# Gates through tanh instead of sigmoid, and the rounding of the next gate weights split around it

**Trace summary.** How to read it: one execution, slowest core, us unless ns; L and a number is a source line. 1 busy time by engine, 2 the same in 40 slices (tenths; PEclk the granted TensorE clock), 3 DMA queues, 4 the chain that set the end, 5 groups by cost and what they waited for, 6 DMA issues and landing times.

```text
span 980.1 us, 19855 instructions
## 1 busy us (share of the span) xinstructions
PE 867.9 (89%) x7522; PEld 624.4 (64%) x7522; DVE 462.0 (47%) x955; ACT 320.6 (33%) x527; POOL 247.4 (25%) x381
## 2 busy tenths in 40 slices
PE   1799969998999998998999999957999969999953
PEld 0398858865777776777666677744777635555521
DVE  3643852002254535574131489575546543455418
ACT  1432302113343534243021222172444441344314
POOL 2177810000010000000000020004556635565440
PEclk9999979799999998999999997958999999999977
DMA  9977563732060312043010251099999999999762
GB/s 310 404 236 275 226 232 147 268 118 96 22 114 17 112 49 97 1 174 115 13 66 21 94 228 44 23 389 403 407 408 408 407 409 407 408 403 408 294 225 107
DMA packets 65240, 210.30 MB, mean 215 GB/s; under 512 B 8166, under 2 KB 8556, under 8 KB 62124
## 3 DMA queue, kind: packets, MB, share of 16 engines
q1 hardware_dynamic: 51536, 175.55, 46.8%
q0 software_dynamic: 9888, 29.16, 8.9%
q10 hardware_dynamic: 3772, 5.00, 1.6%
HBM read 189.71 MB, written 19.98 MB: 214 GB/s over the span
## 4 chain that ended last, share of the span: by engine, by line
PE 62%; DMA 12%; DVE 10%; SPq 5%; ACT 4%; POOL 3%; issue 3%; ACTq 0%; DVEq 0%; POOLq 0%
PE ps L1733 26%; PE ps L1985 10%; PE ps L1650 6%; PE ps L1969 5%; SPq L657 4%; DMA staged<-in_w_up 3%; DMA staged<-in_w_down 3%; PE ps L1719 3%; DMA ring<-in_w_mod 2%; PE ps L1844 2%; PE ps L1787 1%; DVE R_x L1258 1%; POOL R_x L732 1%; PE ps L2012 1%; POOL R_x L731 1%
## 5 line engine op out<-in xcount | busy, mean ns | idle before, releaser
L1985 PE MATMUL ps<-expert_w,R_p 128*32 128x256 f32 x3072 | 179.0, 384 | 16.6 <-DVE R_p L1544 16.0
L1985 PEld LDWEIGHTS ps<-expert_w,R_p 128*32 128x32 f32 x3072 | 104.9, 111 | 82.6 <-DVE R_p L1544 18.3
L1733 PE MATMUL ps<-w_hi,uT_hi 128*128 128x512 f32 x320 | 136.0, 425 | 8.2 <-ACT R_x L983 5.1
L1733 PE MATMUL ps<-w_lo,uT_hi 128*128 128x512 f32 x320 | 129.0, 403 | 0.0
L1213 DVE TENSOR_TENSOR w_lo<-ring,w_hi 128x1024 fp32r<-128x1024 f32 x52 | 66.2, 1301 | 126.5 <-ACT w_hi L886 124.4
L1044 ACT COPY expert_w<-staged 128x1024 f32 (+1 forms) x87 | 86.9, 1045 | 21.3 <-PE ps L1985 9.2
L1969 PE MATMUL ps<-expert_w,R_p 128*32 128x256 f32 x1536 | 92.0, 379 | 0.7 <-ACT R_p L1077 0.7
L1564 DVE COPY expert_w<-staged 128x1024 f32 x105 | 69.5, 696 | 47.7 <-PE ps L1985 18.9
L1733 PEld LDWEIGHTS ps<-w_hi,uT_hi 128*128 128x128 f32 x320 | 62.1, 194 | 25.7 <-ACT R_x L983 6.3
L1969 PEld LDWEIGHTS ps<-expert_w,R_p 128*32 128x32 f32 x1536 | 52.6, 110 | 31.2 <-DVE small L1598 1.1
L1733 PEld LDWEIGHTS ps<-w_lo,uT_hi 128*128 128x128 f32 x320 | 62.1, 194 | 14.8
(11 more groups left out here) (348 smaller groups left out, 1385.4 us busy)
## 6 DMA issues: line engine op xcount, KB each, us to landing
staged<-in_w_up SPq DMA_DIRECT2D x128, 512.0 KB
staged<-in_w_down SPq DMA_DIRECT2D x64, 512.0 KB
ring<-in_w_in SPq DMA_DIRECT2D x11, 2048.0 KB, 9.1
R_d<-in_w_mod SPq DMA_DIRECT2D x13, 1024.0 KB, 6.2
ring<-in_w_mod SPq DMA_DIRECT2D x8, 1024.0 KB, 20.6
y_slots<-R_s ACTq DMA_DIRECT2D x1, 4608.0 KB, 18.8
ring<-in_w_out SPq DMA_DIRECT2D x2, 2048.0 KB, 7.7
R_p<-in_w_mod SPq DMA_DIRECT2D x3, 1024.0 KB, 6.6
```

Source lines behind the costliest of these rows:

```text
L1733: i = mm(out, parts(k)[a][:, tok(j)], w[b][:, k], start=(k == 0 and a + b == 0), stop=(k == KD - 1 and b == 1))
L1985: m = mm(ps[SUB * g:SUB * (g + 1), i, 0:256], xT[i][:, SUB * k:SUB * (k + 1)], expert_w[:, k, 256 * g:256 * (g + 1)], start=(k == 0), stop ...
```

**Timings so far.**

| | us |
|---|---|
| median of 3 runs | 981.28 |
| the three runs | 979.21, 981.95, 981.28 |
| span of the profiled execution | 980.1 |
| TensorE matmul busy | 867.9 (89%) |
| VectorE busy | 462.0 (47%) |
| ScalarE busy | 320.6 (33%) |

**Computes.**

```python
z = u @ w_in
zq, zk, zv, zo, zif, zf, zp, zg = jnp.split(z, IN_SPLITS, axis=-1)
...
hn = ((h - mu) * lax.rsqrt(var + LN_EPS)).reshape(Bn, T, A_W) * ln_a_g
y_a = (hn * jax.nn.sigmoid(zo)) @ w_pa
...
ga, gb, gc = jnp.split(jax.nn.sigmoid(zg), N_BRANCH, axis=-1)
out = (ga * y_a + gb * y_f + gc * y_p) @ w_out
```

**Change tried.** Both sigmoids become Tanh of half the argument, and where the gate was a factor the product is now (tanh + 1) times the other factor, twice what it was. The factor of two is taken out in the variance ahead of the heads' scale (times 4), and in the copies out of the transposes of the merged rows (times 0.5). At the steps that round the next chunk, two pieces are rounded ahead of the Tanh and two behind it.

```diff
             def merge_gate(s):
                 if s in next_chunk:
-                    round_chunk(next_chunk[s])
+                    loaded(act, next_chunk[s])
+                    for q in range(2):
+                        round_piece(next_chunk[s], q)
                 take(act, ("G", s))
                 if s >= 2:
                     was_read(act, ("Y", s - 2))
-                release(nc.scalar.activation(gate_sb[:, s % 2], bank(0), ACT.Sigmoid), ("G", s))
+                release(nc.scalar.activation(gate_sb[:, s % 2], bank(0), ACT.Tanh, scale=0.5), ("G", s))
+                if s in next_chunk:
+                    for q in range(2, 4):
+                        round_piece(next_chunk[s], q)
...
-                release(nc.scalar.activation(o_sig, bank(j % 2), ACT.Sigmoid), ("o", j))
+                release(nc.scalar.activation(o_tanh, bank(j % 2), ACT.Tanh, scale=0.5), ("o", j))
...
-                    nc.scalar.copy(mT_parts(d)[0][:, seg(s)], bank(gbank(name))[:, 0:SEG[s][1]]).then_inc(S["mT_hi_ready"], 1)
+                    nc.scalar.mul(mT_parts(d)[0][:, seg(s)], bank(gbank(name))[:, 0:SEG[s][1]], 0.5).then_inc(S["mT_hi_ready"], 1)
...
-                release(tt(dst if b == 1 else gated, gate_sb[:, s % 2], bank(1), ALU.mult), ("Y", s))
+                release(stt(dst if b == 1 else gated, gate_sb[:, s % 2], 1.0, bank(1), ALU.add, ALU.mult), ("Y", s))
...
-            ts(rstd[:, 0:20], hmv[:, :, 1], EPS, None, ALU.add).then_inc(S["hvar_ready"], 1)
+            ts(rstd[:, 0:20], hmv[:, :, 1], 4.0, 4.0 * EPS, ALU.mult, ALU.add).then_inc(S["hvar_ready"], 1)
...
-                i = tt(hj, hj, o_sig, ALU.mult)
+                i = stt(hj, o_tanh, 1.0, hj, ALU.add, ALU.mult)
...
-                    release(tt(lo[:, seg(s)], bank(gbank(name))[:, 0:SEG[s][1]], hi[:, seg(s)].bitcast(F32), ALU.subtract), name)
+                    release(stt(lo[:, seg(s)], bank(gbank(name))[:, 0:SEG[s][1]], 0.5, hi[:, seg(s)].bitcast(F32), ALU.mult, ALU.subtract), name)
```

More of the change, by code:

```diff
@@ L445, in backbone @@
         change, pair_word, pair_cmp = (numer_flat[:, i * (LAST + 1):(i + 1) * (LAST + 1)] for i in range(3))
-        o_sig = decays[:, :, :].rearrange("p h d -> p (h d)")
+        o_tanh = decays[:, :, :].rearrange("p h d -> p (h d)")
         groups = ["b0", "b1", "b2", "b3", "p4", "p5", "p6", "p7", "p45", "p67"]
```

**Estimate beforehand.** TensorE's matmuls were taken to make up the merge steps' chain. Waits of 5.1 us and up to 4.8 us of clock give at most 9.9 us; 8.5 us expected: 981.28 - 8.5 = 972.8 us, between 969.5 and 977.5.

**Effect.** New time over old: 0.993, so faster.

With the change the kernel takes 974.94 us (median of 10 runs, 970.53 to 978.22); beside it, in 10 runs, the kernel before took 981.52 us. The ratio is 0.993 with a 95% interval of 0.9909 to 0.9952, so the change is worth 6.6 us, and between 4.7 and 8.9 us by the interval. The profiled execution took 974.25 us, its span is 972.4 us, 7.7 us shorter than that of before.

The account below looks back on a forecast made before the run.

Parts of the forecast that it names:

- both waits vanish: Steps 4 and 14: TensorE's 2.1 and 3.0 us waits for the gate's sigmoid should both go, 5.1 us.
- some 1 us: Steps 4 and 14: what stays of the waits if the table load's 1.28 us is not saved.
- Exp and Tanh need no load between them: ScalarE ahead of the gate's function: if so, the change also takes the 1.28 us table load away.
- the slow products behind the waits: Gate products behind both waits: 7.38 and 8.54 us against 5.56 us, taken for a lowered clock after idling.
- 4.8 us: Products behind both waits: up to 1.8 + 3.0 us come back if TensorE's idling goes.
- the one on costs: Chunk changes: small costs; two late casts end 0.6 us later, with about half a microsecond of slack in TensorE's 5.56 us product.
- The slower end that it feared: All six chunk changes: late pieces delay products half a microsecond to one and a half each, near 985 us; slower 0.04.
- two places only: Last steps of gate chunks 4 and 14: the only places where ScalarE ends the chain's steps in the merge.
- VectorE's three-operand forms: VectorE's forms in the changed kernel: should cost what its products cost.
- What was saved was passed on: Behind the last output product: savings pass on, since the expert weights' transfers begin there.
- its terms of 9.9 us: Whole kernel: waits of 5.1 us and clock of up to 4.8 us, together at most 9.9 us; 8.5 us expected.

**Why the mechanism held and the gain came out smaller than forecast.**

The main cause of the 6.6 us: ScalarE held up TensorE at two of the 30 merge steps, the last steps of the first and the third gate chunk (steps 4 and 14). There the Exp of the scan's decays came late, and four weight casts (3.9 us) and a table load (1.28 us) stood between it and the gate's function. TensorE waited 5.1 us in all, and its next gate products ran at a lowered clock. With the casts and the load put back at these two steps alone, and the change kept everywhere else, the kernel took 984.72 us beside 981.66 us before: the gain was gone. With as many loads as before put back on ScalarE, but none ahead of the gate's function at these two steps, it took 975.76 us: the gain was whole.

Point by point:

- The forecast was that both waits vanish, 5.1 us. They did. Neither half would have been enough: with Tanh alone 2.2 us of waiting were left (ratio 0.9953), with the split alone 1.3 us (ratio 0.9974), where the forecast had said some 1 us.
- It supposed that Exp and Tanh need no load between them. They need none: 19 loads of 1283 ns left the merge stage, and ScalarE's busy time fell from 320.6 to 295.2 us. The Trainium skill, "ScalarE: Activation LUTs", section "Table sets: the hidden batching unit", lists both functions in one set; the trace agrees, with 2 loads between 235 and 560 us instead of 21.
- It took the slow products behind the waits for a lowered clock and hoped for 4.8 us from them. The clock was right: before, the mean granted clock was 0.77 in the first one and 0.65 in the second, and after the change 1.00 in both. The size was read from one execution. Its second product took 8.54 us; in the one profile with the casts and loads put back, both products took 7.4 us against 5.6 us. By that profile the two are worth 3.6 us.
- The step that failed is the one on costs. It said that the two late casts end 0.6 us later, by the gate's own time, and gave them half a microsecond of slack, because it looked only at when TensorE needs the weights. That fits step 14, where ScalarE is late: counted from the Exp, the casts end 0.5 us later. At steps 9 and 19, where ScalarE is not late, the split makes it sit through the gate product with two casts undone; at step 9 they end 1.7 us later, counted from the end of the product. The forecast also left out VectorE's own order: the remainders of the late pieces stand ahead of the state update `C_lat` and of the gate multiplies. TensorE then waited 0.8 us at step 9 and 0.3 us at step 19 for VectorE, 1.1 us in all. With the split kept to the two steps where ScalarE was late, those waits were not there, though the time, 974.6 us, can't be told from that of the change.
- The slower end that it feared, late pieces that make TensorE wait at all six chunk changes, did not come. Between 225 and 570 us TensorE's waits for `w_lo` are two, 2.5 us in all, before and after the change alike.
- It named two places only where ScalarE ends a wait of the chain. ScalarE's casts stand on the chain in one more place, which the change leaves as it was: the 2.8 us wait ahead of the head transposes, the same in all seven kernels that were profiled. In the kernel before, the chain there is a cast of the next gate weights (459.07 us, 1.05 us), its remainder (460.15 us, 1.23 us) and, behind it in VectorE's order, the product with the last output gate (461.37 us, 0.61 us), for which TensorE waits. No run here moves these casts.
- VectorE's three-operand forms cost what the products had cost: 687 ns for the gate multiply, 688 ns before.
- What was saved was passed on: by the start of the load that opens the output stage the profile was 7.2 us ahead (558.68 us against 565.91 us), and at the end 7.7 us.

The sum with these sizes: 5.1 us of waits, plus 3.6 us of clock, less 1.1 us of new waits, is 7.6 us. The forecast was 8.5 us, the time 6.6 us with an interval of 4.7 to 8.9 us. In the two profiled executions themselves the sum is 5.1 and 4.8 us, less 1.1 us, less 1.8 us at the first gate product behind the head transposes (7.60 us against 5.80 us before, at a lowered clock): 7.0 us beside the 7.2 us seen. Whether the timed runs lose these 1.8 us as well isn't shown, and the 1 us between 7.6 and 6.6 us wasn't traced to a cause. The forecast came as near as it did in part by luck: it took 1.4 us off its terms of 9.9 us without naming a reason, and that made up for a part of the clock and the new waits that it had wrong.

**What to carry to other kernels.**

An engine with 33% of busy time can still set the pace at two points, and only what stands on it there counts: 24 us of table loads were free where it waited anyway; one load and two casts at each of the two points were not. When an engine's work is pushed behind a release, follow it through the in-order queue of the engine that consumes it, and do so at the steps where the first engine was not late. A short wait of TensorE can cost more than its length, so look at the product behind it and at its clock.

**What the runs showed of the hardware.**

Three things had not been expected.

- The price of a wait jumps. Behind the gate's function at the two steps, waits of 0.2 to 1.6 us (with Tanh alone and with the split alone) were followed by gate products of about 5.85 us at a granted clock of 1.00; waits of 2.1 to 3.1 us (before, and with the casts and loads put back) by products of 7.4 to 8.5 us at a mean of 0.65 to 0.77. So shortening a wait from 3.0 to 1.6 us won 1.4 us of waiting, and 1.5 us or more of clock beside it.
- Where the clock falls behind a wait varies between these kernels. Every one has the same 2.8 us wait ahead of the head transposes. In the kernel before, the clock fell to 0.50 (1.2 GHz) during the transposes, which wait for other engines anyway, and was back at 1.00 in the next gate product, that of step 20, which took 5.80 us. These rows, like those below, give start:end, length and the engines' busy times, with the granted clock third from the end:

```profile
463.00:464.00 1.00, 1.00 (x6) 1.00 (x5) 0.00 (x0) 0.88 (x3) 0.00 (x0) 0.50 1.03 403
...
467.00:468.00 1.00, 1.00 (x4) 0.83 (x5) 0.00 (x0) 0.00 (x0) 0.00 (x0) 1.00 0.00 0
```

With the change it fell in the transposes too, but stayed low into that product, which took 7.60 us:

```profile
455.00:456.00 1.00, 1.00 (x8) 1.00 (x6) 0.00 (x0) 1.00 (x4) 0.00 (x0) 0.54 1.04 408
...
459.00:460.00 1.00, 1.00 (x4) 0.81 (x3) 0.00 (x0) 0.00 (x0) 0.00 (x0) 0.50 0.00 0
```

With the split kept to two steps it did not fall at all in this place:

```profile
454.00:455.00 1.00, 0.64 (x6) 0.40 (x4) 0.00 (x0) 1.00 (x3) 0.00 (x0) 1.00 1.06 414
...
458.00:462.00 4.00, 4.00 (x19) 3.25 (x18) 0.00 (x0) 0.00 (x0) 0.00 (x0) 1.00 0.00 0
```

Each kernel has one profile, so what sets the place isn't shown. But the clock does differ between executions of one kernel: over ten runs of the kernel after, the mean granted clock of the whole run went from 0.937 to 0.948, and the run at 0.937 was the slowest (978.22 us), the one at 0.948 the fastest (970.53 us).

- At step 14 before the change, a table load costs ScalarE 1.30 us from its start to the next function's start (382.91 to 384.21 us), and the cast before it ended at 382.89 us: the load's 1283 ns are nearly all that the switch takes there.
